# Section sums by 32x32 block transposition on VectorE, and norm roots taken with the token in the partition, in a two-layer conditioned decoder trunk

## Chip, core and metric

The kernel runs on one core of one Trainium2 chip. The metric is the device time of one execution in microseconds (us). Engines are named as in the profile: PE (TensorE, matmuls; PEld its weight loads), DVE (VectorE), ACT (ScalarE), POOL (GpSimd) and SP (SyncE, which only issues transfers here).

## What is computed

256 tokens of 1024 channels go through two layers. A conditioning vector c makes, for each layer, six *sections* of 1024 numbers each (shift, scale and gate of the mixer, shift, scale and gate of the channel mixer):

```
c_act = silu(c)
for l in range(2):
    mod = (c_act @ ada_w[l] + ada_b[l])[:, None, :]
    sh1, sc1, g1, sh2, sc2, g2 = split(mod, 6, axis=-1)
    h = rmsnorm(x, norm_mix_w[l]) * (1.0 + sc1) + sh1
    x = x + g1 * hybrid_mixer(h, ...)           # conv | gated recurrence | chunked gating, merged, @ w_o
    h = rmsnorm(x, norm_ffn_w[l]) * (1.0 + sc2) + sh2
    ffn = swiglu(h, ...) if l % 2 == 0 else moe_swiglu(h, ...)   # dense, then 2 of 8 experts
    x = x + g2 * ffn
return rmsnorm(x, final_norm_w)
# rmsnorm(x, w) = x * rsqrt(mean(x*x) + EPS) * w, in float32
```

All weights are float32. Section s of the kernel (0 to 11) is section s % 6 of layer s // 6.

## The kernel before

The activations lie transposed: xT has the channel in the partition, eight chunks (KD = 8) of 256 tokens (T). Weights come in *pieces* of 128x1024 floats through a ring of 11 buffers (`raw`) in one order that is written out by hand (`dense_pieces`); SP loads a piece as soon as the piece 11 places before it is released. Each weight piece is *split* into a high and a low part: ACT copies the high part (`high_parts`, L1282), DVE subtracts it to make the low part (`low_parts`, L1549), and PE multiplies three times (`tile`, `half_rows`, `down`; all through `mm`, L691). Six split slots exist, so ACT and DVE run up to six pieces ahead of PE. Pieces of `ada_w` are not split: DVE multiplies each by one entry of c_act and adds it to an accumulator of 128x1024 (`product`, L1611 for the first of a section, L1614 for the others), and releases the buffer with it.

Every engine runs one queue in program order, and waits on semaphores. PE's results go to units (`open_unit`, four banks psU) and events (`open_event`, two pairs of banks psA), in the order of `unit_plan` and `event_plan`.

A section is summed over the partitions by PE in `ada_sum`: eight float32 matmuls, one for each 128 columns, with the accumulator as stationary operand and 64 columns of ones as the moving one (each is two instructions in the profile). `modulate` on DVE adds the bias (L1625), and for the two scales makes `wm` (L1634). Where the sums stand: section 2 (8 in layer 1) at the end of branch a of the mixer; sections 4 and 3 (10 and 9) behind the output projection, in the norm; section 5 after the fourth pair of the dense FFN; sections 7, 6 and 11 in the norm before layer 1.

A norm inside the network (`norm` on ACT and DVE, `stat_sum` and `stat_pair` on PE; there are three: behind layer 0's mixer, before layer 1, behind layer 1's mixer) goes like this. DVE adds the last output chunks to xT (L2019 behind the mixer, L2070 behind the FFN), ACT squares them two chunks at a time (L1342), DVE sums the squares of the first six chunks (`sum_squares`, L1639 to L1644), and PE sums over the partitions with ones as the moving or stationary operand, which leaves the sum of each token in every partition, 128x256. ACT takes the root (L1300), DVE the reciprocal (L1653) and the product with xT and `wm` (L1658), ACT adds the shift (L1352), DVE makes the low part (L1747), and PE starts on the first chunk. While it waits PE issues section sums and *fills* (`fill`: 128 columns, `stream`: 256 columns), matmuls whose result nobody reads. The norm at the very start is written differently already: its roots have the token in the partition (L1715, L1717), and PE spreads them.

The dense FFN goes over 11 pairs of 128-row units (f = 0 to 21): four weight pieces a pair on PE; DVE then multiplies the two units (L2042, L2036), and does two or three products of sections 5, 6, 7 (`FFN_TAKE`) before it makes the low parts of the pair after next:

```
                if f % 2:
                    pair = f // 2
                    for _ in range(FFN_TAKE[pair]):
                        if done == 2 * KD:
                            modulate(FFN_ADA[0])
                        product(FFN_ADA[done // KD], done % KD)
                        done += 1
```

Behind the second layer's mixer the rows are turned back, the router's logits are formed, and eight experts run as a loop on all engines.

Of the kernel before, what the change touches and what calls it, by code (L numbers as in the profile page):

```python
# [13 lines left out]
P = 128  # L14
# [68 lines left out]
NORM_SUMS = [7, 6, 11]  # L83
# [5 lines left out]
assert sum(FFN_TAKE) == KD * len(FFN_ADA)  # L89
FFN_SUM_AT = next(p for p in range(NF // 2) if sum(FFN_TAKE[:p + 1]) >= KD) + 1  # L90
# [10 lines left out]
FILL_NORM, FILL_LOGITS = 6, 2  # L101
# [3 lines left out]
def unit_plan():  # L105

    plan = [("c", "D")] + [(("x", j), "A") for j in range(4)] + [(("vec", 0), "A")]
    for l in range(DEPTH):
# [10 lines left out]
        if l == 0:  # L119
            plan += [(("ffn", j), "D") for j in range(NF)] + [(("mod", s), "D") for s in NORM_SUMS]  # L120
# [6 lines left out]
def event_plan():  # L127

    plan = []
    for l in range(DEPTH):  # L130
        if l == 0:
            plan += [((0, "norm1"), "A"), (("half", 0), "D"), (("half", 1), "D")]
        else:
            plan += [((1, "norm1"), "A")]
# [3 lines left out]
        plan += [((l, "norm2"), "A"), (("ada", 6 * l + 3), "D")]  # L138
        if l == 0:
            plan += [(("ada", FFN_ADA[0]), "D")]  # L140
            plan += [("down0", "D"), ("down1", "D")]
# [10 lines left out]
def unit_signals():  # L152
# [8 lines left out]
    for key in keys[:first] + EVENT_UNITS + keys[first:]:  # L161
# [10 lines left out]
        else:  # L172
            direct += 1
            used += NF if key == ("mod", NORM_SUMS[0]) else 0
# [88 lines left out]
def program(nc, x, c, ada_w, ada_b, norm_mix_w, norm_ffn_w, w_in, conv_w, lb_logits, hgrn_norm_w,  # L263
# [3 lines left out]
    with ExitStack() as ctx:  # L267
# [64 lines left out]
        ix8 = sb("ix8", [P, 2, 8], U32)  # L332
        ov = sb("ov", [P, 8, NE * JEX])
# [28 lines left out]
        norm_acc = {s: merged[:, 4 * n:4 * n + 4, :].rearrange("p a b -> p (a b)") for n, s in enumerate(NORM_SUMS[:2])}  # L362
# [18 lines left out]
        s_sqsum = sem("squares_summed")  # L381
        s_dn = sem("down_first_bank_of_pair_ready")
# [7 lines left out]
        s_half = sem("half_section_summed")  # L390
        s_hf = sem("first_chunks_ready")
# [76 lines left out]
        def accumulator(s):  # L468
            return scale_acc if s % 6 == 4 else norm_acc.get(s, adacc[:, :])
# [121 lines left out]
        def _(pool):  # L591
# [44 lines left out]
            pool.wait_ge(s_ev, EVENT_AT[("ada", 9)] + 1)  # L636
# [29 lines left out]
        def _(pe):  # L666
# [11 lines left out]
            def open_event(key):  # L678
                n = events[0]
                assert EVENTS[n][0] == key, (key, EVENTS[n])  # L680
                if n >= 2:
                    who = EVENTS[n - 2][1]
                    if who == "yl":
# [86 lines left out]
            def stat_pair(bank, count, j):  # L770

                pe.wait_ge(s_sq, 4 * (count - 2) + j + 1)
                for k in range(2):
                    last = mm(bank[:, 0:T], ones[:, :], sig[:, j, k * T:(k + 1) * T], j == 0 and k == 0,
                              j == 3 and k == 1)
                if j == 3:
                    last.then_inc(s_ev, 1)
                return last

            def stat_sum(bank, n):  # L780

                pe.wait_ge(s_sqsum, n + 1)
                return mm(bank[:, 0:T], ones[:, :], sig[:, 0, 0:T], True, False)

            def ada_sum(s, bank=None, ks=range(KD)):

                pe.wait_ge(s_afree, ADA_DONE[s])
                if bank is None:
                    bank = open_unit(("mod", s)) if s in NORM_SUMS else open_event(("ada", s))[0]
                acc = accumulator(s)  # L790
                for k in ks:
                    last = mm(bank[:, k * WIDE:(k + 1) * WIDE], acc[:, k * P:(k + 1) * P], ones[:, 0:WIDE], True, True)
                if ks[-1] == KD - 1:
                    last.then_inc(s_unit if s in NORM_SUMS else s_ev, 1)

# [123 lines left out]
            def mixer(l):  # L919
# [37 lines left out]
                for n, b in enumerate(BRANCHES):  # L957
# [13 lines left out]
                    if n == 0:  # L971
                        ada_sum(6 * l + 2)
# [24 lines left out]
            def dense_ffn():  # L997

                for pair in range(NF // 2):
                    banks = [open_unit(("ffn", 2 * pair + m)) for m in range(2)]  # L1000
# [1319 lines left out]
```

## Time and profile before

| | |
|---|---|
| median of 3 runs | 1497.26 us (1496.41 to 1498.6) |
| the profiled execution | 1496.42 us |
| its span, first to last instruction | 1494.9 us |
| PE busy | 1482.9 us, 99% |
| DVE busy | 1278.4 us, 86% |
| ACT busy | 955.0 us, 64% |
| PE's granted clock, mean | 0.999 |

The span is what the trace shows; the profiled execution's own time has some 1.5 us around it. Busy time of PE is from the start of a matmul to its modelled end, so matmuls in a row overlap a little, and a fill counts as busy too: a busy PE says that its queue does not stand still, not that all its work is needed.

### The profile page before, as it was taken

The page shows a single profiled execution, that of the slowest core. Times are in us where ns is not written, and L with a number is a line of the kernel's source. Part 1 is how long each engine was busy: PE and PEld are TensorE (multiplying, and loading weights), DVE is VectorE, ACT ScalarE, POOL GpSimd, SP SyncE. Part 2 cuts the span into 40 slices and gives each one's busy share as a digit, 9 for nine tenths or more (in the row PEclk, how much of TensorE's full clock was granted, in tenths as well). Part 3 has the DMA queues.
Part 4 walks back from the last instruction along what each step waited for, and adds up shares of the span by engine and source line. Part 5 has one row for each costly group of instructions (what it writes and reads, how often), then busy time and mean ns, then how long its engine had stood idle before and what let it go on. Part 6 is the DMA issues. An engine that isn't in the chain of part 4 may idle for free. (4 is left out here: it accounts for less than half of the span.)

```text
span 1494.9 us, 24158 instructions
## 1 busy us (share of the span) xinstructions
PE 1482.9 (99%) x8409; PEld 1301.9 (87%) x8409; DVE 1278.4 (86%) x1504; ACT 955.0 (64%) x1135; POOL 42.7 (3%) x73
## 2 busy tenths in 40 slices
PE   9999999999999999999999999999999999999997
PEld 8999889999999999889988888888888888888886
DVE  5999688777766799587799999999999999999998
ACT  3635345444535535345688787888878888788885
POOL 5000000000000000000010000000000000000100
PEclk9999999999999999999999999999999999999999
DMA  9956599388994756498399999999999999999993
GB/s 349 314 167 232 199 324 302 127 299 297 382 409 161 230 164 231 143 326 305 117 400 401 410 393 405 365 385 401 362 397 369 382 403 362 397 366 383 411 393 137
DMA packets 208410, 470.88 MB, mean 315 GB/s; under 512 B 16156, under 2 KB 89044, under 8 KB 208340
## 3 DMA queue, kind: packets, MB, share of 16 engines
q1 hardware_dynamic: 204576, 457.27, 83.5%
q0 software_dynamic: 3488, 12.59, 2.1%
q8 instruction: 43, 0.70, 0.2%
q14 instruction: 27, 0.22, 0.0%
q10 hardware_dynamic: 276, 0.09, 0.0%
HBM read 454.69 MB, written 15.21 MB: 314 GB/s over the span
## 5 line engine op out<-in xcount | busy, mean ns | idle before, releaser
L1282 ACT ACTIVATE split<-raw 128x1024 fp32r<-128x1024 f32 x748 | 778.9, 1061 | 293.7 <-PE psU L691 137.6
L2089 DVE TENSOR_TENSOR split<-raw,split 128x1024 fp32r<-128x1024 f32 x528 | 616.9, 1219 | 22.8 <-ACT split L1282 10.5
L691 PE MATMUL psU<-split,yS 128*128 128x512 f32 x2448 | 564.6, 390 | 0.1
L691 PEld LDWEIGHTS psU<-split,yS 128*128 128x128 f32 x2448 | 457.9, 188 | 94.9 <-DVE split L2089 0.7
L1549 DVE TENSOR_TENSOR split<-raw,split 128x1024 fp32r<-128x1024 f32 x220 | 262.2, 1220 | 81.7 <-ACT split L1282 81.0
L691 PE MATMUL psU<-hS,split 128*128 128x256 f32 x2400 | 293.4, 284 | 0.5 <-DVE hS L1747 0.5
L691 PEld LDWEIGHTS psU<-hS,split 128*128 128x128 f32 x2400 | 289.8, 192 | 1.2 <-issue 0.6
L691 PE MATMUL psA<-split,hidE 128*128 128x512 f32 x1056 | 246.0, 392 | 0.0
L691 PEld LDWEIGHTS psA<-split,hidE 128*128 128x128 f32 x1056 | 196.4, 188 | 40.2
L691 PE MATMUL psU<-split,hS 128*128 128x512 f32 x816 | 190.1, 390 | 0.0
L691 PEld LDWEIGHTS psU<-split,hS 128*128 128x128 f32 x816 | 152.2, 188 | 31.3
L691 PE MATMUL psA<-hid_hi,split 128*128 128x256 f32 x352 | 63.5, 283 | 0.0
L1425 ACT ACTIVATE sig<-psU 128x512 f32<-128x512 f32 x24 | 13.1, 596 | 72.1 <-PE psU L691 72.1
L1614 DVE SCALAR_TENSOR_TENSOR adacc<-raw,cact,adacc 128x1024 f32<-128x1024 f32 x42 | 53.8, 1280 | 1.6 <-DMA raw<-in_ada_w_dram 0.2
L691 PEld LDWEIGHTS psA<-hid_hi,split 128*128 128x128 f32 x352 | 55.0, 192 | 0.0
L2245 DVE TENSOR_TENSOR hidE<-psA,hidE 128x512 fp32r<-128x512 f32 (+1 forms) x48 | 29.4, 641 | 14.4 <-ACT hidE L1282 14.4
L1282 ACT ACTIVATE hidE<-psA 128x512 fp32r<-128x512 f32 (+1 forms) x48 | 25.3, 560 | 18.2 <-PE psA L1183 18.2
L691 PE MATMUL psA<-hid,split 128*128 128x256 f32 x128 | 36.2, 283 | 0.0
L2238 DVE TENSOR_TENSOR sig<-sig,psU 128x512 f32<-128x512 f32 (+1 forms) x48 | 29.3, 637 | 6.6 <-PE psU L691 6.6
L1282 ACT ACTIVATE work<-psU 128x512 f32<-128x512 f32 x26 | 14.6, 600 | 22.7 <-PE psU L691 22.2
L1490 ACT ACTIVATE sig<-psU 128x512 f32<-128x512 f32 (+1 forms) x48 | 25.3, 561 | 4.1 <-PE psU L691 4.1
L1183 PEld LDWEIGHTS psA<-ident,sig 128*128 128x128 f32 x176 | 21.2, 141 | 4.2
(275 smaller groups left out, 837.7 us busy)
## 6 DMA issues: line engine op xcount, KB each, us to landing
raw<-in_moe_w_dram SPq DMA_DIRECT2D x496, 512.0 KB, 5.9
raw<-in_w_in_dram SPq DMA_DIRECT2D x114, 512.0 KB, 5.8
raw<-in_ada_w_dram SPq DMA_DIRECT2D x96, 512.0 KB, 7.2
raw<-in_ffn_w_dram SPq DMA_DIRECT2D x66, 512.0 KB, 8.1
raw<-in_moe_w_dram SPq DMA_DIRECT2D x64, 256.0 KB, 6.3
raw<-in_w_o_dram SPq DMA_DIRECT2D x16, 512.0 KB, 5.5
token_rows<-sc SPq DMA_DIRECT2D x11, 512.0 KB, 12.8
raw<-in_w_br_a_dram SPq DMA_DIRECT2D x8, 512.0 KB, 5.8
```

The source lines that it names most:

```text
L691: return pe.matmul(o, a, b, start=start, stop=stop, skip_group_check=True)
L1183: last = pe.transpose(T_BANKS[g % 2][:, m * CAP:(m + 1) * CAP], sig[0:CAP, 2 + g % 2, m * P:(m + 1) * P], ident[0:CAP, 0:CAP])
L1282: return act.activation(o, i, ACT.Copy)
L1425: act.activation(sig[:, j, :], bank[:, :], ACT.Sigmoid).then_inc(s_uA, 1)
L1490: act.activation(sig[0:CAP, g % 2, 0:width], psU[3 if g == MIXED else g % 2][0:CAP, 0:width], ACT.Silu).then_inc(s_silu, 1)
L1549: TTN(split[:, n % SPL, 1, :], raw[:, SPLIT_POS[n] % RAW, :], split[:, n % SPL, 0, :].bitcast(F32), ALU.subtract).then_inc(s_lo, 1)
L1614: STT(acc, raw[:, pos % RAW, :], cact[:, k:k + 1], acc, ALU.mult, ALU.add).then_inc(s_afree, 1)
L2089: TTN(split[:, slot, 1, :], raw[:, (RAW0 + n) % RAW, :], split[:, slot, 0, :].bitcast(F32), ALU.subtract).then_inc(s_lo, 1)
L2238: TTN(sig[0:CAP, 2 + g % 2, 0:width], s, three, ALU.mult).then_inc(s_hrow, 1)
L2245: TTN(h_lo, T_BANKS[g % 2][:, 0:len(tiles) * CAP], h_hi.bitcast(F32), ALU.subtract).then_inc(s_hlo, 1)
```

## The change

**Sums.** DVE *folds* an accumulator when its last product is done: it transposes it in 32x32 blocks, in place, and reduces each block's 32 columns to one, which leaves 128x32. PE then needs one matmul with a constant combiner that adds the four groups of 32 partitions and copies the result to all four. `modulate` picks the right columns for each group of 32 partitions, in four additions. Sections 4 and 3 (10 and 9) are summed ahead of the last output bank, 7 and 6 after the tenth pair of the FFN; 11 stays in the norm before layer 1. All of them but 4 and 10 use one accumulator.

```diff
+LATE_SUM = 11
+PAIR_SUMS = [(4, 3), (10, 9), (7, 6)]       # (lead, follow): one bank, one signal
+FOLD_AT = {s: n for n, s in enumerate(ADA_ORDER[2:])}
+PAIR_AT = NF // 2 - 2
-FILL_NORM, FILL_LOGITS = 6, 2
+FILL_SQUARES, FILL_ROOT, FILL_NORM, FILL_LOGITS = 1, 3, 4, 3
...
+            def fold(s):
+                acc = accumulator(s)
+                dve.wait_ge(s_afree, ADA_DONE[s])
+                link(dve.transpose(acc, acc))
+                settle()
+                dve.tensor_reduce(red[FOLD_AT[s] % 2], acc.rearrange("p (j q) -> p j q", q=32), axis=AX_X,
+                                  op=ALU.add).then_inc(s_fold, 1)
...
             def modulate(s):
...
+                for c in range(4):
+                    own = slice(32 * c, 32 * c + 32)
+                    sums = bank[own, col:col + 32].rearrange("p (m c) -> p c m", c=4)[:, c, :]
+                    ins = TTN(mod[own, l, 8 * part:8 * part + 8], sums, vecs[own, ADA_B + 8 * s:ADA_B + 8 * s + 8], ALU.add)
...
             # DVE, branches of the mixer, before the unit (n, j):
+                        if (n, j) == (0, 3):
+                            fold(6 * l + 2)
+                        if (n, j) == (1, 3):
+                            fold(6 * l + 3)
             # DVE, output projection, before unit j:
+                    if j == 1:
+                        fold(6 * l + 4)
+                    if j == 3:
+                        modulate(6 * l + 4)
+                        modulate(6 * l + 3)
             # DVE, dense FFN
+                if f == 2 * PAIR_AT + 2:
+                    modulate(FFN_ADA[2])
+                    modulate(FFN_ADA[1])
...
                         product(FFN_ADA[done // KD], done % KD)
                         done += 1
+                        if done % KD == 0:
+                            fold(FFN_ADA[done // KD - 1])
             # DVE, down projection
+                    if done == KD:
+                        fold(DOWN_ADA[0])
             # PE
+            def ada_sum(s, bank=None):
+                pe.wait_ge(s_fold, FOLD_AT[s] + 1)
...
+                last = mm(bank[:, col:col + 32], comb[:, :], red[FOLD_AT[s] % 2], True, True)
...
             # PE, output projection
+                        if j == 3:
+                            ada_sum(6 * l + 4, scale)
+                            ada_sum(6 * l + 3, scale)
             # PE, dense FFN
+                    if pair == PAIR_AT:
+                        ada_sum(FFN_ADA[1], ada_sum(FFN_ADA[2]))
```

**Norms.** In the three norms inside the network the sums of squares have the token in the partition (the squares as stationary operand), the seventh and the eighth chunk are squared one by one, the root and the reciprocal are of 128x2, DVE makes two diagonal matrices of the reciprocals, and PE spreads them to all partitions with ones as the stationary operand. DVE reads the roots from that bank.

```diff
+            def stat_sum(bank, count, part=0):
+                pe.wait_ge(s_sqsum, count)
+                for tt in range(TT):
+                    last = mm(bank[:, tt * WIDE:(tt + 1) * WIDE], sig[:, 2 if part else 0, tt * P:(tt + 1) * P],
+                              ones[:, 0:WIDE], part == 0 and tt == 0, False)
+            def stat_chunk(bank, n, m):
+                pe.wait_ge(s_sq, 5 * n + 4 + m)
+                for tt in range(TT):
+                    last = mm(bank[:, tt * WIDE:(tt + 1) * WIDE], sig[:, 3, m * T + tt * P:m * T + (tt + 1) * P],
+                              ones[:, 0:WIDE], False, m == 1)
...
+            def spread_roots(bank, n):
+                for tt in range(TT):
+                    pe.wait_ge(s_rdiag, 2 * n + tt + 2)
+                    last = mm(bank[:, T + tt * P:T + (tt + 1) * P], ones[:, :], diag[:, tt, :], tt == 0, tt == 1)
+                last.then_inc(s_ev, 1)
...
             # PE, behind the mixer
-                stat_sum(stat, 2 * l)
-                ada_sum(6 * l + 4, scale)
-                stat_pair(stat, 2 * l + 2, 3)
-                ada_sum(6 * l + 3)
+                stat_sum(stat, 3 * l + 1)
...
+                    stream(first, FILL_SQUARES)
+                for m in range(2):
+                    stat_chunk(stat, 2 * l, m)
+                if l == 0:
+                    fill(first, FILL_ROOT)
+                    spread_roots(stat, 0)
             # PE, before layer 1
+                stat_sum(stat, 2).then_inc(s_used, 1)
+                stream(late, FILL_SQUARES)
+                stat_sum(stat, 3, 1)
+                for m in range(2):
+                    stat_chunk(stat, 1, m)
+                fill(late, FILL_ROOT)
+                spread_roots(stat, 1)
+                stream(late, FILL_NORM)
+                ada_sum(LATE_SUM, late)
             # PE, behind layer 1's mixer: between the first and the second turn of xT
+                    spread_roots(stat, 2)
             # ACT
+                std(vst[:, 2:4], bank[:, 0:2 * WIDE:WIDE], D).then_inc(s_rms, 1)
             # DVE
-                link(dve.reciprocal(rstd[:, :], rstd[:, :]))
+                link(dve.reciprocal(vst[:, 4:6], vst[:, 2:4]))
+                settle()
+                for tt in range(TT):
+                    TS(diag[:, tt, :], ident[:, :], vst[:, 4 + tt:5 + tt], None, ALU.mult).then_inc(s_rdiag, 1)
+                roots = event((l, "norm2" if second else "norm1"))[0][:, T:2 * T]
```

The combiner is made at the start of the program by two small DVE instructions. Before layer 1, DVE sums the squares of the first two pairs of chunks behind the fourth chunk's addition and those of the third pair behind the sixth's.

## Rows read from the trace of the kernel before

**Rows 1.** The page, busy time of each engine, share of the span, instructions.

```profile
PE 1482.9 (99%) x8409; PEld 1301.9 (87%) x8409; DVE 1278.4 (86%) x1504; ACT 955.0 (64%) x1135; POOL 42.7 (3%) x73
```

**Rows 2.** Waits of PE: who, for whom, us in total, times, longest.

```profile
PE psU L691 <- DVE work L2219: 0.8, 1, 0.8
```

**Rows 3.** Timeline, PE, end of branch a, layer 0: start, us, operation, count.

```profile
177.22 1.89 PE L691 MATMUL psA<-ones,adacc 128*128 128x64 f32 x16
178.92 11.17 PE L691 MATMUL psU<-split,hS 128*128 128x512 f32 x48
```

**Rows 4.** Timeline, dense FFN: DVE, ACT and PE; brackets: idle before, and releaser.

```profile
318.99 1.23 DVE L1549 TENSOR_TENSOR split<-raw,split 128x1024 fp32r<-128x1024 f32 x1 [1.36 <-ACT split L1282]
...
386.43 1.06 ACT L1282 ACTIVATE split<-raw 128x1024 fp32r<-128x1024 f32 x1 [2.29 <-DMA raw<-in_ffn_w_dram]
390.00 2.67 DVE L1614 SCALAR_TENSOR_TENSOR merged<-raw,cact,merged 128x1024 f32<-128x1024 f32 x2
392.58 4.62 DVE L1549 TENSOR_TENSOR split<-raw,split 128x1024 fp32r<-128x1024 f32 x4
...
324.79 25.43 PE L691 MATMUL psU<-hS,split 128*128 128x256 f32 x210
405.53 0.28 PE L691 MATMUL psA<-hid_hi,split 128*128 128x256 f32 x1
```

**Rows 5.** Timeline, DVE, routing: small instructions in a row.

```profile
732.33 0.17 DVE L2124 TENSOR_TENSOR route<-psU,route 128x16 f32<-128x16 f32 x1 [1.28 <-PE psU L691]
732.42 0.15 DVE L2125 COPY route<-psU 128x8 f32<-128x8 f32 x1
...
734.24 0.18 DVE L2153 TENSOR_REDUCE items<-picked 128x3 f32<-128x24 f32 x1
```

**Rows 6.** Timeline, DVE, end of branch a, layer 0.

```profile
177.42 1.29 DVE L2001 TENSOR_TENSOR merged<-sig,psU 128x512 f32<-128x512 f32 x2 [1.01 <-PE psU L691]
182.64 0.75 DVE L1611 TENSOR_SCALAR adacc<-raw,cact 128x1024 f32<-128x1024 f32 x1
```

**Rows 7.** Timeline, DVE and ACT, output projection and norm of layer 0.

```profile
261.73 1.22 DVE L1549 TENSOR_TENSOR split<-raw,split 128x1024 fp32r<-128x1024 f32 x1 [0.52 <-ACT split L1282]
263.60 0.88 DVE L2019 SCALAR_TENSOR_TENSOR xT<-psU,mod,xT 128x256 f32<-128x256 f32 x2 [0.64 <-PE psU L691]
...
269.36 0.88 DVE L2019 SCALAR_TENSOR_TENSOR xT<-psU,mod,xT 128x256 f32<-128x256 f32 x2 [0.75 <-PE psU L691]
...
270.27 0.63 ACT L1342 ACTIVATE sig<-xT 128x512 f32<-128x512 f32 x1 [2.67 <-DVE xT L2019]
...
274.82 1.28 DVE L1658 SCALAR_TENSOR_TENSOR merged<-xT,wm,rstd 128x256 f32<-128x256 f32 x3
```

**Rows 8.** Timeline, DVE, norm before layer 1.

```profile
469.58 0.87 DVE L2070 SCALAR_TENSOR_TENSOR xT<-psA,mod,xT 128x256 f32<-128x256 f32 x2
...
475.19 1.28 DVE L1658 SCALAR_TENSOR_TENSOR merged<-xT,wm,rstd 128x256 f32<-128x256 f32 x3
```

**Rows 9.** Timeline, DVE and PE, norm behind layer 1's mixer.

```profile
718.28 0.88 DVE L2019 SCALAR_TENSOR_TENSOR xT<-psU,mod,xT 128x256 f32<-128x256 f32 x2 [3.03 <-PE psU L691]
...
723.74 3.25 DVE L1658 SCALAR_TENSOR_TENSOR merged<-xT,wm,rstd 128x256 f32<-128x256 f32 x8
...
724.21 1.03 PE L691 MATMUL psU<-sgub,ones 128*128 128x256 f32 x4
```

**Rows 10.** Timeline, ACT and DVE: small steps (a root, a reciprocal, a diagonal's like).

```profile
252.61 0.29 ACT L1300 ACTIVATE early<-eps 128x1 f32<-128x1 f32 x1
...
14.45 0.16 DVE L1715 RECIPROCAL vst<-vst 128x2 f32<-128x2 f32 x1
14.64 0.29 DVE L1717 TENSOR_SCALAR work<-ones,vst 128x128 f32<-128x128 f32 x1
```

**Rows 11.** Tail by the microsecond: stretch, length, PE busy (instructions), granted clock, DMA share, GB/s.

```profile
1487.00:1488.00 1.00, 0.95 (x3) 1.00 0.00 0
...
1492.00:1493.00 1.00, 0.00 (x0) 0.74 0.97 371
```

More of the change, by code:

```diff
@@ L82 @@
 DOWN_ADA = [11]
-NORM_SUMS = [7, 6, 11]
+LATE_SUM = 11
+PAIR_SUMS = [(4, 3), (10, 9), (7, 6)]
+LEADS = [lead for lead, _ in PAIR_SUMS]
+FOLLOWS = {follow: lead for lead, follow in PAIR_SUMS}
 LAST_ROWS = 3
@@ L332, in program @@
         ix8 = sb("ix8", [P, 2, 8], U32)
+        comb = sb("comb", [P, P])
+        red0 = sb("red0", [P, 32])
         ov = sb("ov", [P, 8, NE * JEX])
@@ new lines, in ada_sum @@
+            def ada_sum(s, bank=None):
+                pe.wait_ge(s_fold, FOLD_AT[s] + 1)
+                if bank is None:
+                    bank = open_unit(("mod", s)) if s == LATE_SUM else open_event(("ada", s))[0]
+                col = WIDE if s in FOLLOWS else 0
+                last = mm(bank[:, col:col + 32], comb[:, :], red[FOLD_AT[s] % 2], True, True)
+                if s not in LEADS:
+                    last.then_inc(s_unit if s == LATE_SUM else s_ev, 1)
+                return bank
@@ L1333, in norm @@
                     high_parts(used + SPL - LAST_ROWS)
-                for j in range(4):
+                for j in range(3):
                     if second:
@@ L1605, in product @@
                 if k == 0:
-                    if s > 1 and s % 6 != 4 and s not in norm_acc:
-                        last = [t for t in ADA_ORDER if t != 1 and t % 6 != 4 and t not in norm_acc]
-                        last = last[last.index(s) - 1]
-                        dve.wait_ge(*((s_unit, SIGNAL["mod", last][1]) if last in NORM_SUMS else
-                                      (s_ev, EVENT_AT[("ada", last) if last else ("half", 1)] + 1)))
+                    if s == 2:
+                        dve.wait_ge(s_ev, EVENT_AT[("half", 1)] + 1)
+                    elif s % 6 != 4:
+                        dve.wait_ge(s_fold, FOLD_AT[s])
                     TS(acc, raw[:, pos % RAW, :], cact[:, 0:1], None, ALU.mult).then_inc(s_afree, 1)
@@ L1618, in modulate @@
                 l, part = s // 6, s % 6
-                unit_sum = s in NORM_SUMS
-                if unit_sum:
+                late = s == LATE_SUM
+                col = WIDE if s in FOLLOWS else 0
+                if late:
                     dve.wait_ge(s_unit, SIGNAL["mod", s][1])
-                bank = psU[UNIT_AT["mod", s] % 4] if unit_sum else event(("ada", s))[0]
-                dst = mod[:, l, 8 * part:8 * part + 8]
-                sums = bank[:, :].rearrange("p (k r) -> p k r", r=WIDE)[:, :, 0]
@@ L2076, in _ @@
                         if e:
-                            sum_squares(1)
+                            dve.wait_ge(s_sq, 5 + 3)
+                            TTN(sig[:, 2, 0:T], sig[:, 2, 0:T], sig[:, 2, T:2 * T], ALU.add).then_inc(s_sqsum, 1)
+                    elif e and m == 2:
+                        ins.then_inc(s_x6, 1)
                     else:
```

126 lines of the change are left out of this document (67 added, 59 removed).

## Prediction

> **What bounds the kernel now.** I read the page first: TensorE is busy over 99% of the span [rows 1], and in the list of its waits nothing after the start is longer than 0.8 us [rows 2]. So the time is the length of TensorE's own queue. Some of that queue is padding, though: while a norm runs through ACT and DVE, TensorE sums sections and issues fills. I therefore read the timeline at every place the diff touches and asked of each what TensorE would wait for there. A change counts where it shortens TensorE's queue or makes TensorE wait.
>
> Five places matter: the end of branch a in each layer, the norm behind layer 0's mixer, the dense FFN, the norm before layer 1, and the norm behind layer 1's mixer. All the rest (levels, experts, tail) moves along unchanged, shifted by their sum.
>
> **Prices.** A section sum costs TensorE 16 instructions, from 177.22 to 178.92: 1.70 us, 0.106 each; the group reads 1.89 us, so the last result is 0.3 us behind its start [rows 3]. The new sum is two of these, 0.21 us: about 1.5 us less a sum.
>
> What DVE pays instead is the *fold*: a transposition and a reduction over 1024 columns. Neither is in the trace at that size. The nearest rows: a two-operand subtraction of 128x1024 takes 1.23 us (318.99) [rows 4]; the one reduction, 24 elements, takes 0.18 us, so it shows a fixed cost only [rows 5]; a one-operand product of 128x1024 takes 0.75 us [rows 6]. Bounds: 1.5 us (twice 0.75) and 3.7 us (three times 1.23, should one of the two go twice over the data). I take 1.23 each, as each writes or reads element by element across blocks, plus 0.05 for the wait between them: **2.5 us** from the start to the result, 2.4 until the next DVE instruction starts.
>
> `modulate` grows from one small addition to four, on 32 partitions each. Back to back, small DVE instructions start 0.09 us apart (732.33, 732.42) though each lasts 0.15 to 0.17 [rows 5]; that is the lower end, and 0.20 with a wait between them the upper. I take 0.17: for two sections and the scale 8 x 0.17 + 0.2 = 1.55 us, with 0.92 as the lower end. The Trainium skill, VectorE: DVE Perf Modes, section "Two Vector instructions with no wait between them", says that an instruction which starts in another group of 32 partitions than the last one is held until that has finished; no row here shows it, and by it the sum would keep the 1.55 us, while by the spacing of the rows it would be 0.6 us less.
>
> **Part 1, branch a, once per layer.** DVE folds section 2 (8 in layer 1) behind its third product with branch a's banks. That product starts at 177.42, straight after TensorE's last matmul of the branch [rows 3, 6]. Two of them take 1.29, so the second would start 0.60 later. Now the fold starts at 178.02 and is done at 180.52. TensorE's next instruction is exactly this sum. It waits from 177.4 to 180.57, needs 0.21, and starts the next gate at 180.78 instead of 178.92: **+1.86 us**, twice **+3.7**. Nothing covers it: TensorE is in order. Queued behind it are the gates of branch c, whose first three weight pieces are already split, so no second wait follows; DVE needs the sum only after one more product. Bounds: +0.9 to +3.1 each with the fold's.
>
> The folds of sections 3 and 9 (end of branch c) lie in DVE's later waits for ACT's copies and TensorE's banks. Section 10's lies in layer 1's output projection, where no FFN pieces are split, so DVE waits anyway. Section 11's lies in the down projection, where the split runs far ahead. I cost them at nothing; uncovered, each would cost at most its 2.5 us. The combiner is built while DVE waits for the condition.
>
> **Part 2, the norm's chain.** From the start of the last two additions to x to the start of the norm's products it now takes 274.82 - 269.36 = 5.46 us in layer 0 [rows 7], 475.19 - 469.58 = 5.61 [rows 8], 723.74 - 718.28 = 5.46 [rows 9]. New: additions 0.88; square of half the size, 0.40 as an estimate from 0.63 [rows 7]; TensorE's last two matmuls, four instructions, 0.62; root of two columns 0.29; reciprocal 0.16; two diagonals at 0.29, the second 0.25 behind the first [rows 10]; spread of the second, two instructions, 0.41; and six hand-overs at 0.05. Sum **3.45 us, 2.0 to 2.15 less**. Bounds: half of that gain if the hand-overs cost 0.2 each; 0.3 more if the two diagonals follow at once.
>
> *Layer 0, behind the mixer.* Here the gain meets DVE. Between the first addition and the last at 269.36 DVE now idles only 0.52 + 0.64 + 0.75 = 1.91 us [rows 7]. The edit adds the fold of section 4 (2.4) and both `modulate`s (1.55) ahead of the last additions: 3.95. The last additions come 2.05 us late and use up the gain; besides, the second square waits for a later addition, and two copies of ACT queue behind it, which DVE wants: about 0.3. **+0.35 us**; -0.6 with the lower prices, +1.5 with the upper.
>
> *Before layer 1.* The same chain; both `modulate`s are gone from it and the adds are not later: **-2.2 us**.
>
> *Behind layer 1's mixer.* Two sums go ahead of the last output bank, 0.43 us, and the chain gives 2.0: the products start 1.55 earlier, at 722.2. But TensorE still issues eight transposes (0.85) and three fills behind the spread; two fills, four instructions, take 1.03 [rows 9], so three 1.5. It reaches the logits at about 724.4 instead of 725.2: **-0.9 us**.
>
> **Part 3, the dense FFN.** The sum of section 5 saves 1.5 us and those of 7 and 6 add 0.4 (they came from the norm). But DVE's chain here has no slack left. From 324.79 to 405.53 TensorE does seven pairs, 11.53 each [rows 4]; the eleventh pair (f = 20, 21) starts at 393.99. Its first weight piece is split by DVE from 392.58, done at 393.80: **0.19 us ahead of need**. Before that DVE does two products (390.00 to 392.6), and before that it waited for ACT's copy, which had waited 2.29 us for its transfer [rows 4]. The new fold of section 7 stands right between these products and that split. The piece is ready at 396.2, TensorE waits from 392.5 and starts the pair at 396.3: **+2.3 us**, and the 1.5 saved are lost in it. The folds of 5 and 6 stand likewise behind the third and the sixth pair, but there DVE next waits for ACT's copies (1.36 us at 318.99), and again before the pair's end, and the pieces are ready well ahead. Bounds: -1.05 with a lead above 2.5 us, +3.5 with the upper fold.
>
> **Sum:** 3.7 + 0.35 - 2.2 - 0.9 + 2.3 = **+3.25 us** on the profiled execution's 1496.42 (span 1494.90 and 1.5 around it), 1499.7. That execution lies 0.84 below the median of the runs shown, so as a median 1497.26 + 3.25 = **1500.5**.
>
> **Rivals.**
>
> *The FFN keeps its lead, not slower.* Its 0.19 us lead hangs on when a transfer landed. Place: the split before the eleventh pair; it decides from 2.4 us earlier on. Then the FFN term is -1.05: sum -0.1, **1497.2**. For it: one execution, and a transfer sets the time. Against: TensorE comes 1.5 us sooner, so the lead must grow to about 4 us. Chance 0.20, with half-way cases.
>
> *The fold is cheap.* At 1.5 us, 1 us goes from each of four waits: -0.75, **1496.5**; with the lead kept in part, 1494. For it: one-operand work at 0.75 [rows 6]. Against: no one-operand row moves data between partitions or shrinks it. 0.10.
>
> *TensorE's clock falls in the waits.* They are 3.2 us long, and about 3.5 in the FFN. In the tail, TensorE ends at 1487.95 and the granted clock is still 1.00 until it falls to the lower of its two levels, 1.2 GHz, inside 1492 to 1493 (mean 0.74, so at about 1492.5), 4.5 us on [rows 11]. Against: these waits are shorter. For: one fall is one sample. No work is shown at the low level; if it lasts as long as that idle stretch, half of 4.5 us is lost: 2.2 each, one to three falls, **1502.7 to 1507**. TensorE: Matmul & The Clock Gate in the Trainium skill, section "Why this matters for your kernels", warns of idle gaps between bursts of matmuls for this reason; by it each of the three waits would be in danger. 0.13.
>
> *The norm's chain is not shorter*: each tiny step pays a hand-over of 0.2. Then 1 us returns at each of three norms: **1503.5**. Against: the first norm's like steps take the prices above. 0.07.
>
> **Numbers.** My forecast 0.50, its own range 1498.5 to 1502.5. Of it 0.29 lies above the 0.2% (3.0 us, about what a measurement here can tell from no change), 0.21 within. The clock and the longer chain add 0.20 to slower. The kept lead gives 0.17 within, 0.03 faster; the cheap fold 0.04 and 0.06. Slower 0.49, same 0.42, faster 0.09. Range 1496.0 to 1504.0: down to the cheap fold, up to one fall; outside about 0.15.
>
> **What would show it.** After: two waits of TensorE of about 3.2 us for a DVE reduction at the ends of branch a; one near the eleventh pair for a split of DVE; the last output additions of layer 0 about 2 us late against TensorE; a chain of 3.4 us from the last additions to the norm's products. Wrong I am if the reduction or transposition reads under 1 us, if the eleventh pair starts without a wait, or if the granted clock drops.

## The result

| | before | after |
|---|---|---|
| median | 1496.76 us (1496.22 to 1498.6, 6 executions) | 1504.67 us (1501.89 to 1509.08, 6 executions) |
| profiled execution, its span | 1496.42, 1494.9 us | 1503.83, 1502.2 us |
| mean granted clock of TensorE | 0.998 to 0.999 | 0.992 to 0.996 |

The changed kernel is slower: ratio 1.0057, 95% interval 1.0045 to 1.0068. The forecast was 1500.5 with a range up to 1504.0. The sign was right; the median lies 4.2 us above the forecast and 0.7 above the range. The six executions of the changed kernel go by their mean clock: 1501.89 us at 0.996, 1503.83 to 1504.99 at 0.994, 1508.57 at 0.993 and 1509.08 at 0.992.

### The profile page after: what moved, and what is told of

It reads as the page before. It is cut to its first block and busy times, and to the rows that moved or that the text cites. A ratio compares the mean times of both kernels' runs of the same rounds, so it can differ in the third digit from the quotient of the medians.

```text
span 1502.2 us, 24051 instructions
## 1 busy us (share of the span) xinstructions
PE 1480.0 (99%) x8325; PEld 1296.6 (86%) x8325; DVE 1302.8 (87%) x1562; ACT 954.8 (64%) x1138; POOL 42.4 (3%) x73
## 5 line engine op out<-in xcount | busy, mean ns | idle before, releaser
L706 PE MATMUL psU<-split,hS 128*128 128x512 f32 x816 | 194.1, 396 | 0.0
L1667 DVE SCALAR_TENSOR_TENSOR adacc<-raw,cact,adacc 128x1024 f32<-128x1024 f32 x56 | 71.7, 1280 | 2.6 <-DMA raw<-in_ada_w_dram 0.2
```

The costliest lines, as they stand in the source:

```text
L706: return pe.matmul(o, a, b, start=start, stop=stop, skip_group_check=True)
L1667: STT(acc, raw[:, pos % RAW, :], cact[:, k:k + 1], acc, ALU.mult, ALU.add).then_inc(s_afree, 1)
```

## The profile after

The page, busy time of each engine: TensorE is still busy 99% of the span, which by itself tells nothing of the 7 us [rows 1].

```profile
PE 1480.0 (99%) x8325; PEld 1296.6 (86%) x8325; DVE 1302.8 (87%) x1562; ACT 954.8 (64%) x1138; POOL 42.4 (3%) x73
```

TensorE's waits (who, for whom, us in total, times, longest), where before nothing past the start was over 0.8 us [rows 2]:

```profile
PE psA L706 <- issue: 6.5, 2, 3.2
PE psA L706 <- ACT sig L1387: 3.0, 2, 2.4
...
PE psA L706 <- DVE rstd L1720: 0.8, 2, 0.5
...
PE psU L706 <- DVE split L1599: 0.6, 1, 0.6
...
PE psA L706 <- DVE total L1675: 0.3, 1, 0.3
```

The two of 3.2 us are the ends of branch a, that of 2.4 the norm behind layer 0's mixer; the last two lie in the FFN. The timeline at the end of branch a, DVE and TensorE, in layer 0 and TensorE in layer 1:

```profile
177.69 1.24 DVE L1673 STREAM_TRANSPOSE adacc<-adacc 128x1024 f32<-128x1024 f32 x1
178.96 1.22 DVE L1675 TENSOR_REDUCE red<-adacc 128x32 f32<-128x1024 f32 x1
180.70 0.74 DVE L1689 TENSOR_TENSOR mod<-psA,vecs 32x8 f32<-32x8 f32 x4
...
180.28 0.38 PE L706 MATMUL psA<-red,comb 128*128 128x32 f32 x2 [3.23 <-issue]
180.50 1.96 PE L706 MATMUL psU<-split,hS 128*128 128x512 f32 x5
...
632.91 0.60 PE L706 MATMUL psA<-total,comb 128*128 128x32 f32 x2 [3.23 <-issue]
633.33 6.99 PE L706 MATMUL psU<-split,hS 128*128 128x512 f32 x19
```

The fold takes 1.24 + 1.22, and TensorE's sum starts 0.1 us behind it: the wait is what was forecast. But the matmuls of the gate behind it take 0.37 to 0.39 us each on average, against 11.17 / 48 = 0.23 before [rows 3]. The windows say why (stretch, length, busy PE, PEld, DVE, ACT, POOL with instructions, granted clock, DMA share, GB/s), at the ends of branch a in both layers and at the norm between:

```profile
180.00:181.00 1.00, 0.72 (x4) 0.71 (x5) 0.97 (x4) 0.98 (x2) 0.00 (x0) 1.00 0.06 25
181.00:182.00 1.00, 1.00 (x4) 0.76 (x4) 0.91 (x4) 0.00 (x0) 0.00 (x0) 0.55 0.00 0
184.00:185.00 1.00, 1.00 (x5) 0.81 (x4) 1.00 (x2) 0.00 (x0) 0.00 (x0) 0.74 0.00 0
...
276.00:277.00 1.00, 0.74 (x5) 0.74 (x6) 0.80 (x2) 0.60 (x2) 0.00 (x0) 0.84 0.90 351
280.00:281.00 1.00, 1.00 (x6) 0.90 (x6) 0.85 (x3) 0.33 (x1) 0.00 (x0) 0.95 0.00 0
...
631.00:632.00 1.00, 0.00 (x0) 0.00 (x0) 0.96 (x2) 1.00 (x2) 0.00 (x0) 0.83 0.00 0
638.00:639.00 1.00, 1.00 (x4) 0.78 (x4) 1.00 (x2) 0.19 (x1) 0.00 (x0) 0.75 0.00 0
```

The clock falls from 2.4 to 1.2 GHz three times, for 3.4, 3.4 and 6.8 us (the first from 181.1 to 184.5: 0.55 and 0.74 are means over a microsecond of the full clock, 1.00, and the low one, 0.50; the others are read likewise). In layer 0 it falls after TensorE has started again, in layer 1 within the wait.

The norm behind layer 0's mixer, DVE, ACT and PE, to be read against [rows 7]:

```profile
272.88 2.36 DVE L1599 TENSOR_TENSOR split<-raw,split 128x1024 fp32r<-128x1024 f32 x2
275.27 0.88 DVE L2095 SCALAR_TENSOR_TENSOR xT<-psU,mod,xT 128x256 f32<-128x256 f32 x2
...
276.26 1.61 PE L706 MATMUL psA<-ones,sig 128*128 128x64 f32 x8 [2.40 <-ACT sig L1387]
...
280.15 1.26 DVE L1725 SCALAR_TENSOR_TENSOR merged<-xT,wm,psA 128x256 f32<-128x256 f32 x3 [1.26 <-PE psA L706]
```

The last additions stand behind the fold, both modulations and two splits. TensorE waits 2.4 us for their squares, and its share of the chain then runs at the low clock: from the additions to the products it takes 275.27 to 280.15, 4.88 us.

The FFN around the tenth and eleventh pair, DVE and PE [rows 4]:

```profile
392.96 2.67 DVE L1667 SCALAR_TENSOR_TENSOR adacc<-raw,cact,adacc 128x1024 f32<-128x1024 f32 x2
395.66 1.25 DVE L1673 STREAM_TRANSPOSE adacc<-adacc 128x1024 f32<-128x1024 f32 x1
396.94 1.22 DVE L1675 TENSOR_REDUCE total<-adacc 128x32 f32<-128x1024 f32 x1
...
398.21 0.41 PE L706 MATMUL psA<-total,comb 128*128 128x32 f32 x2 [0.26 <-DVE total L1675]
...
399.44 4.79 PE L706 MATMUL psU<-hS,split 128*128 128x256 f32 x38 [0.59 <-DVE split L1599]
```

And the last additions and the products of the two other norms [rows 8, 9]:

```profile
474.82 0.87 DVE L2156 SCALAR_TENSOR_TENSOR xT<-psA,mod,xT 128x256 f32<-128x256 f32 x2
478.62 1.26 DVE L1725 SCALAR_TENSOR_TENSOR merged<-xT,wm,psA 128x256 f32<-128x256 f32 x3 [0.61 <-PE psA L706]
...
726.62 0.87 DVE L2095 SCALAR_TENSOR_TENSOR xT<-psU,mod,xT 128x256 f32<-128x256 f32 x2 [1.84 <-PE psU L706]
730.43 3.22 DVE L1725 SCALAR_TENSOR_TENSOR merged<-xT,wm,psA 128x256 f32<-128x256 f32 x8 [0.61 <-PE psA L706]
```

At the full clock the chain takes 3.80 and 3.81 us, against 5.61 and 5.46 before and a forecast of 3.45.

**The account.** TensorE does the same 7296 matmuls on split weights in every kernel here. How much later than before each starts, and where that lateness jumps, gives a place its price without any reading of causes. In us, good to about 0.1, one profiled execution each, which need not be the median one (the labels are those of the experiments below):

| place | forecast | after | e1 | e3 | e4 | f3 | g1 |
|---|---|---|---|---|---|---|---|
| before the first | 0 | -0.35 | +0.34 | +0.20 | +0.08 | -0.24 | -0.18 |
| branch a, layer 0 | +1.86 | **+3.48** | +1.89 | +4.89 | +1.91 | +1.89 | 0 |
| norm behind layer 0 | +0.35 | **+2.11** | +3.01 | +0.95 | -1.24 | +0.95 | -1.20 |
| FFN | +2.3 | **+0.07** | +6.08 | +3.17 | +1.05 | +1.12 | +0.92 |
| norm before layer 1 | -2.2 | -2.08 | -2.07 | -2.07 | -2.07 | -2.07 | -2.08 |
| branch a, layer 1 | +1.86 | **+4.49** | +1.89 | +3.48 | +3.48 | +1.89 | 0 |
| norm behind layer 1 | -0.9 | -0.82 | -0.81 | -0.82 | +0.86 | -0.81 | -0.76 |
| last matmul | +3.25 | +7.07 | +10.49 | +9.97 | +4.20 | +2.82 | -3.39 |

What is missing to the last line is slow drift, under 0.3 us.

## Experiments

**e1, the waits at the ends of branch a padded.**

```diff
-                        ada_sum(6 * l + 2)
+                        bank = open_event(("ada", 6 * l + 2))[0]
+                        stream(bank, 6)
+                        ada_sum(6 * l + 2, bank)
```

> TensorE still waits for the fold at the end of branch a, but spends the wait on six padding matmuls of 256 columns (about 0.5 us each, 3.1 us of the 3.2). Theory (the loss beyond the wait is TensorE's clock, which fell to 1.2 GHz for 3.4 us of layer 0 and 6.8 us of layer 1): the granted clock stays 1.00 behind both places, each costs about +1.9 us against the kernel before instead of +3.5 and +4.5, and the time is about 4.2 us under the changed kernel, near 1500.5. Rival (the gates behind the wait are slow for another reason, such as DVE's late splits or the fold's traffic): the padding changes nothing, 1504.7.

Measured 1503.39 us (ratio to before 1.0042, 1.0029 to 1.0055). Both places cost +1.89 us with a clock of 1.00, in place of 3.48 and 4.49: there the theory holds, and the rival falls. The time hardly moved, though: the median is 1.3 us lower, not 4.2. The profiled execution, at 1507.20 us the slowest of the five, shows where time can go instead: the FFN, +0.07 in the changed kernel's, cost 6.08, and the norm behind layer 0 3.01. In the FFN TensorE waits for section 7's fold, and the clock falls again around that wait. The other executions go by their mean clock too, from 1501.65 us at 0.998 to 1504.86 at 0.996. The timeline, PE:

```profile
401.91 0.64 PE L706 MATMUL psA<-total,comb 128*128 128x32 f32 x2 [2.94 <-DVE total L1677]
```

The windows at both ends of branch a and, between them, at the FFN's end:

```profile
175.00:200.00 25.00, 24.40 (x110) 20.05 (x109) 20.57 (x25) 9.30 (x11) 0.00 (x0) 1.00 0.71 264
...
380.00:405.00 25.00, 21.10 (x163) 20.62 (x162) 19.94 (x23) 10.97 (x17) 0.00 (x0) 0.93 0.99 352
...
620.00:645.00 25.00, 24.40 (x110) 20.03 (x109) 15.92 (x19) 9.00 (x10) 0.00 (x0) 1.00 0.27 96
```

**e2, the sums of sections 2 and 8 four pieces later.**

```diff
                         half_rows([open_unit((l, "gate" + b, 2 * hh + tt)) for tt in range(TT)], 4, hS)
+                        if (n, hh) == (1, 0):
+                            pe.wait_ge(s_comb, 1)
+                            ada_sum(6 * l + 2)
...
-                    if n == 0:
-                        pe.wait_ge(s_comb, 1)
-                        ada_sum(6 * l + 2)
...
-                    if n == 0:
+                    if n == 1:
                         modulate(6 * l + 2)
```

> Sections 2 and 8 are summed by TensorE four weight pieces later, behind branch c's first gate, and their modulation one branch later on DVE; the folds stay. Theory (the wait is only the fold's 2.5 us behind TensorE's last matmul of the branch, and nothing else needs the sum so soon): no wait and no fall of the clock at either place, each is 1.5 us shorter than in the kernel before instead of 3.5 and 4.5 longer, so about 11 us under the changed kernel, near 1493.7. Rival (the fold on DVE makes branch c's splits late, so the wait only moves): a wait of 1 to 2.5 us for a split appears in branch c, 1497 to 1500.

Measured 1500.17 us (1.0023, 1.0014 to 1.0032): 4.5 us under the changed kernel, not 11. The waits and falls at branch a are gone (-1.6 us there), but a split of branch b comes late: +1.78 in layer 0, +1.51 in layer 1. The rival was right on this half. TensorE now comes 1.4 us earlier than in the kernel before, and on DVE the fold of section 3 (2.5 us) and, moved here by this edit, the modulation of section 2 (0.73 us) stand ahead of that split. In the changed kernel TensorE's own wait at branch a had given DVE this time. PE and DVE there:

```profile
220.10 3.02 PE L706 MATMUL psU<-split,hS 128*128 128x512 f32 x12 [1.48 <-DVE split L1599]
...
212.76 1.24 DVE L1673 STREAM_TRANSPOSE adacc<-adacc 128x1024 f32<-128x1024 f32 x1
```

**e3, the norm behind layer 0 padded.**

```diff
-                    stream(first, FILL_SQUARES)
+                    stream(first, 5)
```

> Five padding matmuls of 256 columns instead of one behind the first squares of the norm after layer 0's mixer, where TensorE waits 2.4 us for ACT's squares. Theory (the clock fell there for 3.3 us and this is what the place costs beyond the late additions): the clock stays 1.00, the place costs about +0.4 us against the kernel before instead of +2.1, 1.7 us under the changed kernel, near 1503.0. Rival (the place is late through DVE's fold, modulations and splits alone): no change.

Measured 1504.61 us (1.0053, 1.004 to 1.0066). The place went from +2.11 to +0.95 with a clock of 1.00, so 1.2 us there were the clock (1.7 expected). The time didn't show it: elsewhere the profiled execution, 2.1 us above the median, lost more, +4.89 at layer 0's branch a, the same wait as in the changed kernel with a longer fall, and +3.17 in the FFN. The window at the place:

```profile
260.00:285.00 25.00, 24.14 (x183) 22.72 (x182) 23.03 (x45) 13.24 (x20) 0.00 (x0) 1.00 0.59 185
```

**e4, section 4's fold early, section 3's modulation late.**

```diff
                             if n == 2 and j == 3:
+                                fold(6 * l + 4)
                                 merged_low(2)
...
-                    if j == 1:
-                        fold(6 * l + 4)
                     if j == 3:
                         modulate(6 * l + 4)
-                        modulate(6 * l + 3)
```

and in `norm`, behind the diagonals, `modulate(6 * l + 3)`.

> Section 4's (and 10's) fold moves from behind the first output bank to the end of branch b, where DVE idles 2.6 us, and section 3's (9's) modulation behind the norm's diagonals, where DVE waits for the spread. Theory (in layer 0 the last additions come 2.4 us late because fold and modulations stand ahead of them): the additions start when TensorE's last bank is ready, TensorE's 2.4 us wait for the squares shrinks under 0.5 us, the clock does not fall there, and the place goes from +2.1 to about -2.0 us: about 4 us under the changed kernel, near 1500.6. Rival (the additions are late through the two weight splits ahead of them, which stay): at most 1 us less and the wait stays.

Measured 1504.13 us (1.0046, 1.0034 to 1.0058), only 0.5 us under the changed kernel and not 4. The place itself did what the theory said in the profiled execution, which took 1500.94 us: from +2.11 to -1.24, no wait of TensorE for the squares, clock 1.00. DVE and PE:

```profile
271.84 0.88 DVE L2096 SCALAR_TENSOR_TENSOR xT<-psU,mod,xT 128x256 f32<-128x256 f32 x2 [0.35 <-PE psU L706]
275.64 1.26 DVE L1728 SCALAR_TENSOR_TENSOR merged<-xT,wm,psA 128x256 f32<-128x256 f32 x3
...
272.83 1.10 PE L706 MATMUL psA<-ones,sig 128*128 128x64 f32 x8
```

So the fold and section 3's modulation, not the two splits, which stay, kept the norm's gain from layer 0. In layer 1 the place lost 1.7: the clock fell behind two waits of 0.63 and 0.53 us, which the changed kernel has too, without a fall. At layer 0's branch a, on the contrary, the wait of 3.2 us passed without a fall, and cost +1.91. That the median is 3.2 us above the profiled execution goes with the clock: two executions at 0.997 and 0.998 took 1500.94 and 1499.06 us, the four at 0.994 to 0.996 took 1503.83 to 1506.16. Only the one of 1500.94 us has a trace, so where the others lost their time isn't shown.

**f1, sections 2 and 8 summed as before.** `old_sum` is the kernel before's `ada_sum`.

```diff
-                        ada_sum(6 * l + 2)
+                        old_sum(6 * l + 2, open_event(("ada", 6 * l + 2))[0])
...
-                        if (n, j) == (0, 3):
-                            fold(6 * l + 2)
```

> Sections 2 and 8 alone are summed as in the kernel before (16 instructions of TensorE, no fold, one addition); all else as in the changed kernel. Theory (branch a's two folds cost the wait and the fall of the clock behind it, 3.5 to 4.9 us a layer): both places come back to the kernel before's own time with a granted clock of 1.00, and fold 3 (9), which TensorE's wait had covered, now shows as a wait of up to 1 us for a split in branch b; norm and FFN as in the changed kernel. About 6 us under it, 1498 to 1499. Rival (what the changed kernel loses lies in the norms and the FFN): no more than 2 us under it, 1503.

Measured 1499.49 us (1.0018, 1.0009 to 1.0026): 5.2 under the changed kernel. Branch a cost 0 in both layers and the clock stayed at 1.00. No wait appeared in branch b either, though section 3's fold stands where it stood, at 213.28: TensorE is 0.05 us late behind branch a and 0.09 behind branch b. So the two folds of sections 2 and 8 are worth about 5 us of the 7.9. In the profiled execution, 2.8 us above the median, the rest is the norm behind layer 0 (+2.9, with a fall), the FFN (+3.7) and the norm behind layer 1 (+0.8, with a fall), less the gain of the norm before layer 1. The windows at both ends of branch a:

```profile
175.00:200.00 25.00, 25.00 (x120) 20.97 (x119) 19.59 (x22) 11.36 (x14) 0.00 (x0) 1.00 0.79 290
...
620.00:645.00 25.00, 25.00 (x120) 20.98 (x119) 13.82 (x14) 9.21 (x12) 0.00 (x0) 1.00 0.42 142
```

**f2, the FFN's products three a pair.**

```diff
-FFN_TAKE = [3, 3, 2] * 3 + [0, 0]
+FFN_TAKE = [3] * 8 + [0] * 3
```

> The FFN's 24 products are spread three a pair over the first eight pairs, so section 7's fold stands one pair earlier, ahead of no split that TensorE is close to. Theory (the FFN's loss is this fold ahead of a split with a lead of 0.2 us, with or without the clock behind the wait): no wait near the eleventh pair, the FFN as a whole 1.1 us shorter than in the kernel before (sum 5's 1.57 less 0.42) instead of 0 to 6 longer. The time goes down by 1 to 4 us, near 1502. Rival (the transfers set that time, the fold lies under them): no change there, 1504.7.

Measured 1517.14 us (1.0141, 1.0127 to 1.0156), 12 us slower than the changed kernel, against both theories. TensorE waits 11.4 us for splits, and the clock falls around the two long ones. One reason is a count: three products and a fold in one pair are 1.7 + 4.0 + 2.5 + 4.6 = 12.8 us of DVE work in 11.53 us of TensorE's, while in the changed kernel every fold stands in a pair of two products. The count isn't all: pairs of three products without a fold take DVE 12.6 to 15.1 us here too, where the count gives 10.3, as DVE idles in them for ACT's copies of pieces that haven't landed: at 386.76 DVE has waited 2.38 us for a copy, which had waited 2.55 us for its transfer. How much of the 12 us is the folds and how much these transfers was not separated. PE and DVE:

```profile
369.05 13.13 PE L706 MATMUL psU<-hS,split 128*128 128x256 f32 x96 [4.25 <-DVE split L1599]
...
400.10 4.11 PE L706 MATMUL psU<-hS,split 128*128 128x256 f32 x22 [5.90 <-DVE split L1599]
...
363.73 1.22 DVE L1675 TENSOR_REDUCE red<-adacc 128x32 f32<-128x1024 f32 x1
...
371.15 1.23 DVE L1599 TENSOR_TENSOR split<-raw,split 128x1024 fp32r<-128x1024 f32 x1 [1.11 <-ACT split L1322]
```

**f3, every wait padded.**

e1's and e3's edits, and in the FFN, with one more `stream` behind the sums and small ones in layer 1's norm:

```diff
+                        seven = open_event(("ada", FFN_ADA[2]))[0]
+                        stream(seven, 2)
-                        ada_sum(FFN_ADA[1], ada_sum(FFN_ADA[2]))
+                        ada_sum(FFN_ADA[1], ada_sum(FFN_ADA[2], seven))
```

> Every wait that the change made is padded with matmuls: six of 256 columns at both ends of branch a, five behind layer 0's first squares, two and one around the FFN's last two sums, one and two small ones in the norm behind layer 1's mixer. Theory (all that the prediction missed is TensorE's clock): the granted clock is 1.00 up to the tail in every execution, the runs lie within 1 us of each other, and the time is what the prediction counted without the clock: two waits of 1.9, the norm behind layer 0 about +1, the FFN +1 to +2, the other norms -2.1 and -0.8, so +3 us on the kernel before, 1498.8 to 1500.5. Rival (the spread of the changed kernel's runs, 1501.9 to 1509.1, comes from the transfers): the spread stays.

Measured 1501.53 us (1.0034, 1.0021 to 1.0047); all five executions have a mean clock of 0.999. The windows at the three places:

```profile
175.00:200.00 25.00, 24.40 (x110) 20.03 (x109) 20.55 (x26) 9.98 (x11) 0.00 (x0) 1.00 0.70 252
260.00:285.00 25.00, 24.14 (x181) 22.65 (x181) 23.03 (x47) 13.38 (x21) 0.00 (x0) 1.00 0.50 154
620.00:645.00 25.00, 24.40 (x110) 20.07 (x109) 16.98 (x20) 10.30 (x13) 0.00 (x0) 1.00 0.31 107
```

With the folds and the modulations as in the changed kernel and the clock held, 3.1 us of the median come back, of the 4.2 that the forecast had missed. The profiled execution is the fastest of the five; its span is 1498.0, 3.1 over the span before, where the forecast without the clock was 3.25. The median is 1.0 above the forecast. Half of the expectation failed: the executions spread from 1499.6 to 1504.0, so the clock isn't all of the spread.

**f4, a first version meant to be faster than both kernels.** Sections 2, 3, 8, 9 summed as before (3 and 9 as the padding in the norms), e4's early fold, f2's products.

> A version made from what the runs show: sections 2, 3, 8 and 9 summed as in the kernel before (3 and 9 as the padding of the norm behind the mixer), section 4's fold at the end of branch b, the FFN's products three a pair. It keeps the short norm chain and the short sums of 4, 10, 5, 6, 7 and 11. Theory: branch a and c as in the kernel before; the norms behind the mixers about -1.4 and -1.2, the FFN -1.1, the norm before layer 1 -2.1; no fall of the clock. About 5.8 us under the kernel before, near 1491. Rival (DVE has no place left for the remaining folds): over 1494.

Measured 1506.55 us (1.0066, 1.0053 to 1.0079), with f2's products: the FFN cost +12.3 (waits for splits 9.1 us). The other places came out at 0, -1.2, -2.1, 0 and -0.8 us, within 0.5 of what was expected.

**g1, the same with section 7's fold later in place of f2's products.**

```diff
-                        if done % KD == 0:
+                        if done % KD == 0 and done < 3 * KD:
                             fold(FFN_ADA[done // KD - 1])
+                    if pair == PAIR_AT:
+                        fold(FFN_ADA[2])
...
+                            if (pair, which, q) == (PAIR_AT + 1, 1, 1):
+                                ada_sum(FFN_ADA[1], ada_sum(FFN_ADA[2]))
...
-                    if pair == PAIR_AT:
-                        ada_sum(FFN_ADA[1], ada_sum(FFN_ADA[2]))
...
                 if f == 2 * PAIR_AT + 2:
+                    low_parts(FFN_END + 2)
                     modulate(FFN_ADA[2])
```

> As the fourth version of the last group (sections 2, 3, 8, 9 summed as before, section 4's fold at the end of branch b), but with the changed kernel's own FFN products and section 7's fold moved one pair back on DVE, behind the last products and splits of the tenth pair, its sum into the middle of the eleventh. Theory (three products and a fold do not fit into a pair of 11.53 us: 1.7 + 4.0 + 2.5 + 4.6 = 12.8 us of DVE work, while a pair without products has room): no wait in the FFN, -1.15 us there, norms -1.2, -2.1 and -0.8 as measured: about 5.2 us under the kernel before, near 1491.6, and runs within 2 us. Rival (the FFN loses to the transfers whatever the fold does): 1494 or more.

Measured 1492.76 us (1492.04 to 1493.34; ratio 0.9972, 0.9961 to 0.9982): faster than both, with a mean clock of 0.999 in every execution and a spread of 1.3 us. It is 1.2 us short of what was expected, mostly through one wait ahead of the tenth pair (PE):

```profile
381.45 4.79 PE L709 MATMUL psU<-hS,split 128*128 128x256 f32 x38 [1.83 <-DVE split L1609]
```

**g2, f3 with section 7's fold later**, by g1's edit.

> The version with every wait padded, but section 7's fold and sum moved back as in the version beside it. Its clock stays 1.00, so only the FFN differs. Theory (what is left of the spread between runs, 1499.6 to 1504.0, and 2.7 us of the median are section 7's fold ahead of the eleventh pair's first split): the waits there are gone, about 1498.5, the runs within 1.5 us. Rival (the spread comes from the transfers of the FFN alone): the spread and 1501 stay.

Measured 1499.6 us (1.0022, 1.0013 to 1.0031), 1.9 under f3, which is not clear of the spread. The wait at the eleventh pair is gone, but one of 1.7 us stands ahead of the tenth, and the executions spread as before, 1497.6 to 1503.3 (at clocks of 0.997 to 0.999). The theory of the spread fell; its cause isn't settled, and a mean of 0.997, where the traced execution without a fall has 0.999, says that the clock fell in some of them, at places that no trace shows.

**h1, g1 with section 6's fold later too.** Section 6 gets an accumulator of its own in `merged`.

> The version that beat the kernel before, with section 6 accumulated in a buffer of its own so that its fold too goes behind the tenth pair on DVE, beside section 7's. Theory (the 1.8 us wait for a split ahead of the tenth pair comes from section 6's fold: DVE frees the buffers of the later pieces 2.5 us later, and their transfers start later): the wait is gone, about 1490.8. Rival (TensorE is 3 us ahead there, and the transfers land when they land, as in the kernel before): the wait stays at 1.2 us or more, 1492.3 to 1492.8.

Measured 1494.47 us (0.9983, 0.9974 to 0.9992), slower than g1: its fastest execution, 1493.84, is above g1's slowest. The wait ahead of the tenth pair shrank from 1.83 to 0.49, so most of it hung on section 6's fold, several pairs upstream: without it DVE reaches the tenth pair's split at 378.97 instead of 380.09. But with two folds and two modulations in the eleventh pair TensorE loses 1.9 us at its end, some 0.4 of it the two sums themselves (PE):

```profile
380.33 11.74 PE L711 MATMUL psU<-hS,split 128*128 128x256 f32 x96 [0.49 <-DVE split L1611]
...
401.80 0.41 PE L711 MATMUL psA<-total,comb 128*128 128x32 f32 x2 [0.60 <-DVE total L1693]
...
405.74 0.36 PE L711 MATMUL psA<-hid_hi,split 128*128 128x256 f32 x1 [0.36 <-DVE mod L1714]
```

## Why the prediction was right or wrong

**The prices** were right: fold 2.49 us for a forecast 2.5; four additions of `modulate` 0.74, so 0.19 apart, where 0.17 was taken and two small instructions in [rows 5] are 0.09 apart. The Trainium skill, VectorE: DVE Perf Modes, section "Two Vector instructions with no wait between them", has an instruction that starts in another group of 32 partitions held until the earlier ones have finished. The trace agrees: each of the four starts in another group, and their spacing is no shorter than the 0.15 to 0.17 that such an instruction lasts in [rows 5].

**Part 1** was right as a wait, 1.89 to 1.91 us wherever the clock held (e1, e4, f3) for a forecast 1.86.

**The step that failed** is the clock: the sum has nothing for it, and the rival "TensorE's clock falls in the waits" had 0.13, on the argument that "these waits are shorter" than the 4.5 us of idle in the tail. The runs show the opposite: of eight unpadded waits of 3.2 us in four profiles, six came with a fall; of five of 2.4 us at the norm behind layer 0, all five. By these counts it should have been the forecast. Its price was about right, 2.2 us each: 1.6 and 2.6 at the two ends of branch a, 1.2 at the norm, 5.4 together in the execution profiled. With the clock held, in f3, 3.1 of the 4.2 us by which the median missed come back. The warning of idle gaps that the prediction cited from the Trainium skill, TensorE: Matmul & The Clock Gate, section "Why this matters for your kernels", had been weighed against one tail. The trace agrees with it, and has falls at waits of 2.4 us as well.

**Part 2, layer 0**, was mis-sized: +0.35 forecast, +0.95 with the clock held (e3, f3), +2.11 as it ran. The last additions came 2.7 us late (275.27, against 269.36 + the 3.2 that TensorE was late by then) where 2.05 was forecast, and the wait that this makes was not followed on to the clock. That the fold and section 3's modulation are the reason, e4 shows. The two other norms came out at -2.08 and -0.82 for -2.2 and -0.9, though the chain gained 1.8 and 1.65 and not 2.0 to 2.15. Of that 0.15 is a slip of addition: the chain's terms as listed add up to 3.60, not 3.45. Measured are 3.80.

**Part 3** was mis-sized for the execution profiled: +0.07 instead of +2.3. The forecast took the products ahead of the fold to start as far behind TensorE's entry into the FFN as before. There they started only 2.96 us later (392.96 against 390.00), though TensorE had entered the FFN 5.3 late: the copy that DVE waits for, and the transfer ahead of it, had made up 2.3 us. In the profiled executions of e1, e3, e4 and f3 the place cost 1.05 to 6.08, largely through the very fold named: TensorE waits first for its sum, which the forecast did not count as a wait (2.94 us in e1, 1.24 in e4), then for the split (0.16, 0.59). So place and fold stand, but a single number for them doesn't.

**The sum**: forecast 3.25; the clock adds 5.4, layer 0's norm 0.6, the FFN takes off 2.2, and the start 0.35; the two other norms and a slow drift add the remaining 0.4; the last matmul is 7.07 late. With the clock held (f3's profiled execution) it is 2.82.

**The folds of sections 3 and 9**, put at nothing, cost nothing in the changed kernel, nor in f1, where TensorE has no wait at branch a that could cover them. But there is hardly room: in e2, with TensorE 1.4 us earlier and section 2's modulation beside the fold, branch b cost 1.5 to 1.8.

**What stays open**: why the same wait ends in a fall in one execution and not in the next, and what spreads the executions of f3 and g2 at a clock of 0.997 to 0.999. The FFN, with its range in the table, is a candidate, but that wasn't isolated. Nor was what f2's products cost through transfers.

## What to carry

A wait of TensorE, where TensorE sets the time, is priced twice: its length, and the clock that may fall around it. Here waits of 2.4 and 3.2 us were such. Ask of a wait like these that an edit adds whether some matmul can fill it: padding cost nothing there (branch a took +1.89 us padded, and +1.91 unpadded where no fall came). Work moved from a full engine to one that is 86% busy is free only where that engine idles; find the idle stretch (the end of branch b took a fold of 2.5 us), and count the work and the transfers of each stretch, not the average over the kernel.

## What the runs showed of the hardware

- TensorE's granted clock fell from 2.4 to 1.2 GHz around waits of 3.2 us (six of eight) and 2.4 us (five of five), and in two of seven profiles around two waits of 0.6 and 0.5 us close together. In the FFN it fell at a wait of 2.9 us (e1) and at two of 0.8 and 0.6 close together (e3), and not at waits of 1.7 and 2.0 (f1). It stayed low for 3.4 to 6.8 us, and a fall cost 1.2 to 3.0 us.
- The fall can come after the work has begun again (at about 181.1 in layer 0, where TensorE started at 180.28).
- Padding matmuls of 256 columns in the wait went with a clock of 1.00 at every padded place that a trace shows (e1, e3, f3), and all five executions of f3 have a mean of 0.999.
- On DVE a transposition of 128x1024 in blocks and a reduction of it to 128x32 take 1.24 and 1.22 us, as long as a two-operand subtraction of that size.
